# Interleaving key, value and gate tiles in the prompts' first-layer projection

## The diff under test

Three things, for the prompts in layer 0 alone: the order of the tiles becomes four key or value tiles, then one gate tile, eight times over; the weight blocks are loaded in the order in which that needs them (k0, g0, k1, v0, g1, v1 in place of k0, k1, v0, v1, g0, g1); and the broadcast of the gate row to all partitions with its copy out of PSUM, in group P, stands ahead of tile 18 in place of tile 6. The multiplications that fold the gate row into the output weights stand ahead of tiles 31, 33, 35 and 37. No tile, load or store is added or taken away.

```diff
--- before.py
+++ after.py
@@ -1045,7 +1045,7 @@
                     held = {}
                     order = a_groups(g, l)
                     for at, (part, blk, n, across) in enumerate(order):
-                        if g == "P" and at == 6:
+                        if g == "P" and at == (18 if l == 0 else 6):
                             gate(g, l)
                         if (part, blk) not in held:
                             held[part, blk] = weights()
@@ -1271,6 +1271,10 @@
                     for blk in range(nblk):
                         for n in range(2 * (ntok // 512) if across else 8):
                             out.append((part, blk, n, across))
+                if l == 0 and g != "S":
+                    kv = [x for x in out if x[0] in "kv"]
+                    gates = [x for x in out if x[0] == "g"]
+                    out = [x for i in range(8) for x in kv[4 * i:4 * i + 4] + [gates[i]]]
                 if l == 1 and g != "S":
                     k, v = [[x for x in out if x[0] == part] for part in "kv"]
                     kv = k[:4] + [x for pair in zip(v, k[4:]) for x in pair] + v[4:]
@@ -1389,7 +1393,8 @@
                                     out_fill(g, l, 0)
                                 if l == 0 or g == "P":
                                     out_fill(g, l, 1)
-                            fill(d_evin if l == 0 else d_odin, base + blk * 256)
+                            col = (0, 1, 2, 6, 3, 4, 7, 5)[blk] if l == 0 and g != "S" else blk
+                            fill(d_evin if l == 0 else d_odin, base + col * 256)
                         if g == "S" or l == 0:
                             pool.wait_noted(((g, l, "proj"), "pe"))
                         if g == "S":
@@ -2267,9 +2272,9 @@
                     pieces = [] if s else [0, 1] if g == "P" else [1] if l == 0 else []
                     folds = [(j, part) for j in pieces for part in range(2)]
                     for at, (part, blk, n, across) in enumerate(a_groups(g, l)):
-                        if g == "P" and at == 6:
+                        if g == "P" and at == (18 if l == 0 else 6):
                             gate(g, l)
-                        if part == "g" and n % 2 == 1 and folds:
+                        if (part == "g" and n % 2 == 1 if l == 1 else at in (31, 33, 35, 37)) and folds:
                             fold_gate(g, l, *folds.pop(0))
                         if across:
                             c2, tb = divmod(n, 2)
```

## What the kernel has to compute

```python
def even_mixer(h, ctx_k, ctx_v, rope, filt, lam, lam_init, w_in, w_out, ...):
    hy_u, hy_g, q, k, v, df_g = jnp.split(h @ w_in, EV_SPLITS, axis=-1)
    ...                                   # Hyena branch: y_a
    new_k, new_v = k, v                   # 512 columns each, outputs in float32
    o = diff_attention(q, k, v, lam)
    o = rms_norm(o, subln_g) * (1.0 - lam_init)
    y_b = o.reshape(b, length, DF_HEADS * DF_DV) * jax.nn.silu(df_g)
    return jnp.concatenate([y_a, y_b], axis=-1) @ w_out, (new_k, new_v)
...
    xp = xp + gate_p * out_p              # gate_p is the "gate row" of the modulation
```

## Baseline

| what | us |
|---|---|
| median of 3 runs | 841.66 (839.25 to 843.66) |
| profiled execution, its own time | 840.24 |
| its span, core 1, the slowest | 838.8 |
| spans of the other prompt cores 3, 5, 7 | 836.8, 830.4, 835.8 |
| spans of the latent cores 0, 2, 4, 6 | 817.0, 821.0, 821.8, 814.3 |
| PE, DVE, ACT busy on core 1 | 700.7, 486.5, 438.9 |
| ACT idle before L1831 (copy to a slot), store of ndk or ndv came last, all of core 1 | 43.3 |

### Its profile

One profiled execution on the slowest core, in us unless ns is written; L12 is line 12 of the kernel. 1 busy time (PEld: TensorE's weight loads), 2 busy tenths in 40 slices (PEclk: granted clock), 3 DMA queues, 4 the chain that ended last, 5 costly groups with the idle time before them and its releaser, 6 DMA issues.

```text
span 838.8 us, 14582 instructions; the slowest of 8 cores (814.3 to 838.8 us)
## 1 busy us (share of the span) xinstructions
PE 700.7 (84%) x4848; PEld 399.8 (48%) x4848; DVE 486.5 (58%) x920; ACT 438.9 (52%) x922; POOL 138.4 (17%) x108
## 2 busy tenths in 40 slices
PE   1269999997786988999988859889898989898883
PEld 0134444465634654444567336635644554553451
DVE  1564766783327985758753258843543663570575
ACT  2703579431355856554522368569545538844542
POOL 3000020120022421201210044202005411010000
PEclk9999999998997999999999979999998999999998
DMA  8991993689725007665889260039734006594012
GB/s 175 244 147 36 192 161 40 78 103 167 151 58 77 3 1 97 76 79 76 100 130 151 74 101 2 1 54 165 147 67 51 1 2 79 88 187 152 26 77 103
DMA packets 102363, 77.98 MB, mean 93 GB/s; under 512 B 3753, under 2 KB 97611, under 8 KB 102284
## 3 DMA queue, kind: packets, MB, share of 16 engines
q0 software_dynamic: 82240, 45.88, 43.3%
q1 hardware_dynamic: 20044, 31.10, 11.0%
HBM read 101.87 MB, written 20.97 MB: 146 GB/s over the span
## 4 chain that ended last, share of the span: by engine, by line
PE 51%; DVE 20%; ACT 11%; DMA 9%; issue 8%; DVEq 0%; ACTq 0%; POOLq 0%; POOL 0%; SPq 0%
PE pball L992 13%; PE pball L858 11%; PE pball L1211 10%; PE pball L1081 4%; DVE sb_region L2181 4%; DMA ndk<-sb_ring 4%; DVE sb_x L2544 3%; DMA ndv<-sb_ring 2%; ACT sb_region L1768 2%; DVE sb_region L2184 2%; ACT sb_region L1771 2%; DMA sb_x<-w_mod 2%; PE pball L1113 2%; PE pball L699 2%; PE pball L1167 1%
## 5 line engine op out<-in xcount | busy, mean ns | idle before, releaser
L1840 ACT ACTIVATE sb_region<-pball 128x1024 bf16<-128x1024 f32 x64 | 63.6, 1019 | 42.0 <-PE pball L1113 41.9
L992 PE MATMUL pball<-sb_hT,sb_wbuf 128*128 128x512 bf16 x320 | 74.0, 385 | 1.4 <-DVE sb_gate_bc L2525 1.4
L992 PE MATMUL pball<-sb_region,sb_wbuf 128*128 128x512 bf16 x320 | 74.1, 385 | 0.0
L1831 ACT COPY sb_ring<-pball 128x256 f32<-128x256 f32 x80 | 29.2, 372 | 76.6 <-DMA ndv<-sb_ring 21.9
L1211 PE MATMUL pball<-sb_wide,sb_ybuf 128*128 128x256 bf16 (+1 forms) x256 | 48.1, 332 | 10.9 <-DVE sb_x L2544 9.7
L992 PEld LDWEIGHTS pball<-sb_hT,sb_wbuf 128*128 128x128 bf16 x320 | 30.9, 99 | 38.7 <-issue 4.6
L992 PEld LDWEIGHTS pball<-sb_region,sb_wbuf 128*128 128x128 bf16 x320 | 31.0, 99 | 36.8 <-issue 2.7
L2095 DVE SCALAR_TENSOR_TENSOR sb_region<-sb_region,sb_vA 128x1024 f32<-128x1024 f32 x24 | 30.8, 1285 | 30.3 <-ACT sb_region L1700 30.3
L2450 DVE COPY sb_small<-pball 128x6 f32<-128x6 f32 x32 | 5.0, 157 | 74.5 <-PE pball L1167 74.5
L1167 PE MATMUL pball<-sb_region 128*128 128x130 bf16 x512 | 39.6, 236 | 9.9 <-DVE sb_ring L2472 9.7
L1646 ACT ACTIVATE sb_ring<-sb_x 128x1024 bf16<-128x1024 f32 (+1 forms) x32 | 33.1, 1035 | 27.9 <-DVE sb_x L2544 27.9
(11 more groups left out here) (208 smaller groups left out, 1523.3 us busy)
## 6 DMA issues: line engine op xcount, KB each, us to landing
sb_wbuf<-ev_w_in POOLq DMA_DIRECT2D x20, 512.0 KB, 8.5
sb_x<-xp SPq DMA_DIRECT2D x16, 512.0 KB, 8.4
y_p<-sb_x SPq DMA_DIRECT2D x16, 512.0 KB, 3.1
sb_wbuf<-od_w_in POOLq DMA_DIRECT2D x14, 512.0 KB, 7.3
sb_ring<-ev_w_in POOLq DMA_DIRECT2D x12, 512.0 KB, 8.8
sb_x<-w_mod POOLq DMA_DIRECT2D x4, 1024.0 KB, 34.5
sb_modw<-w_mod POOLq DMA_DIRECT2D x8, 512.0 KB, 6.3
sb_ring<-w_mod POOLq DMA_DIRECT2D x8, 512.0 KB, 7.4
```

What stands on the lines that cost most here:

```text
L992: mm = te.matmul(pb[b], wb[:, kc, c2 * 128:(c2 + 1) * 128], HT(*a.tag)[:, kc, tb * 512:(tb + 1) * 512], start=(kc == 0), stop=(kc == 7))
L1840: ac.activation(E[i % 8], pball[:, b * 512:(b + 2) * 512], AF.Exp, scale=a.scale).then_inc(*done("att_act", (a.tag, "E", i)))
```

## Measured

New time over old: 0.9939, so faster.

| what | before | after |
|---|---|---|
| median of 20 runs | 841.41 us | 836.84 us |
| ratio, 95% interval | | 0.9939 [0.9924, 0.9955] |
| span of the slowest core in the profiled execution | 838.8 (core 1) | 832.0 (core 7) |
| projection of P, cores 1, 3, 5, 7 | 60.2, 63.1, 55.0, 59.8; mean 59.5 | 54.5, 55.8, 56.1, 59.3; mean 56.4 |
| projection of Q, cores 1, 3, 5, 7 | 55.4, 55.9, 53.1, 55.1; mean 54.9 | 51.8, 51.8, 52.6, 52.2; mean 52.1 |

A forecast was written before the change was run, and what follows sets the result against it. The prompt cores' layer-0 projections were taken to bound the kernel, down to the latents' 822 us. P at 54.5 us (6 less) and Q at 52.5 (3 less) took 9 us off, giving 832.5 us, range 826 to 839.

The forecast's parts named there:

- The prompt cores set the end: Layer-0 projection: prompt cores end some 16 us after the latents, so time won there counts until the latents' 822 us.
- The store waits mostly go, 3 us left in P and 2 in Q: Layer-0 key and value tiles: of 14 us lost in P and 9 in Q, 3 and 2 remain.
- The second gate block waits 4 to 5 us for the buffer of the first: Each group: g1's load into g0's buffer needs about 7.9 us, only 3.6 us of value tiles between; 4 to 5 lost.
- The work itself, 46 us in each group: TensorE in P and Q: 16 key tiles of about 1.0 us, 16 value tiles of 0.90, eight gate tiles 15.5 together.
- The copy of the gate row costs about 1 us wherever it stands: Projection of P: the gate row's copy costs about 1 us at any place in the tile order.
- The sum: Both projections: P 46 + 3 + 4.5 + 1 = 54.5 us, Q 46 + 2 + 4.5 = 52.5, 9 us off the path.
- The case of weight loads landing late for the second key block and the first value block as well: k1 and v0 in each group: with g1, three waits of 5 us, kernel about 850 us; slower given 0.04.

## Afterwards

### Why it became faster by less than forecast

The main cause of the gain: four key or value tiles and a gate tile take 5.2 to 5.7 us of TensorE, about as long as a store needs to land (5.1 us in the median before), so most of each store is hidden behind that work. ScalarE's idle time behind stores in P fell from 21.3 to 6.7 us on core 1, the projection of P from 59.5 to 56.4 us and that of Q from 54.9 to 52.1 in the mean of the four prompt cores, 5.9 us in all, and the kernel from 841.4 to 836.8 us (ratio 0.9939 [0.9924, 0.9955]). With three quarters of the stored rows left out in the old order the two projections took 54.7 and 48.6 us, so the stores did hold them back there.

The new order is not the only way to the gain in P. There the order alone, with the gate row left ahead of tile 6, gave 55.1 and 56.3 us in two profiled executions, the later gate row alone 55.8, and both together 56.4 and 56.1. In Q, which has no gate row, the gain of 2.8 us is the order's; there the later row alone left 54.2 us, 0.7 under before with nothing changed in Q, which shows how far such means vary.

What takes back part of the gain: TensorE now stands 5.0 us in P and 4.7 in Q for the weights of the second gate block, g1, and then loses another 2.5 and 2.0 us at a lower clock. The forecast had the wait and left out the clock; that is the largest term it missed.

The forecast had 9 us, 6 in P and 3 in Q, and 832.5 us. Point by point:

- **The prompt cores set the end: right.** The latents end at 821.2 us at most in the profiled execution, and the prompt cores' span outside the two projections did not move (721 us in the mean of both traces).
- **The store waits mostly go, 3 us left in P and 2 in Q: right.** 2.4 us are left in P in the mean of the four cores, all at key tiles, and 1.0 to 1.8 us in Q, 1.4 in the mean.
- **The second gate block waits 4 to 5 us for the buffer of the first: right, with 4.5 us taken in the sum.** Measured 4.5, 4.6, 5.0 and 5.8 us in P, 4.4 to 4.8 in Q. The load of the value block v1 was issued right behind that of g1, and g1 was used 8.9 us after its issue on core 7, against the 7.9 us used in the sum. With the first tile of g1 put four value tiles later the wait was 1.5 us, the projections took 52.7 and 47.7 us, and the kernel 827.7 us (ratio to before 0.9822 [0.9772, 0.9872]). On the same chip the changed kernel with the gate row ahead of tile 6 took 833.4 us, its projections 55.1 and 52.3. So this wait and what follows it cost about 6 us there. That is more than the 4.6 us that the change gained in its own runs, and less than the 8.7 us that the new order gained on that chip (842.1 to 833.4 us).
- **What was left out: TensorE's clock behind that wait.** The sum took the new wait as 4.5 us and nothing more, so the clock stood in it at nothing, without a reason. The stretches of core 7 after the change (window, its length, busy us of PE, PEld, DVE, ACT and POOL, then PEclk, DMA share, GB/s) show it in the third column from the end:

```profile
213.50:219.30 5.80, 0.05 (x1) 0.00 (x0) 0.65 (x2) 0.37 (x1) 0.00 (x0) 0.92 1.20 179
219.40:222.60 3.20, 3.20 (x8) 1.10 (x9) 0.00 (x0) 0.00 (x0) 0.00 (x0) 0.50 0.87 135
222.70:227.40 4.70, 4.70 (x33) 3.71 (x32) 0.93 (x3) 1.71 (x4) 0.00 (x0) 0.74 0.11 33
227.50:239.00 11.50, 11.50 (x87) 8.30 (x86) 8.03 (x14) 4.54 (x11) 0.00 (x0) 1.00 0.30 100
```

  After 5.8 us without matmuls the clock is 0.50 of full speed (1.2 GHz) over the gate tile, 0.74 over the next four tiles together, and full (2.4 GHz) again from 227.5 us. The gate tile takes 3.57 us and not 1.89, the value tiles 4.84 and not 3.66: 2.9 us on top of the wait in P on this core. Over the four prompt cores it is 1.5 to 2.9 us in P, 2.5 in the mean, and 1.6 to 2.8 in Q, 2.0 in the mean. Where the wait was cut to 1.5 us the clock stayed at 1.00. The Trainium skill, "TensorE: Matmul & The Clock Gate", section "Part 1: The HAM clock gate (the "warmup" mystery)", describes a gate with these two rates, low after idleness and released by activity; the trace agrees in both levels.
- **The work itself, 46 us in each group: too long by 2.5 us.** At full clock a round of four key tiles and a gate tile takes 5.66 us and one of value tiles 5.22, eight rounds 43.5 us. Most of the difference is the same clock. The 15.5 us for eight gate tiles were read on core 1 behind a wait of 3.1 us for stores; on core 5 they took 13.98 us. Core 1 before (columns as above), in P, first after the wait for the gate row's copy, then over the first and the later gate tiles:

```profile
197.30:203.00 5.70, 5.67 (x32) 4.18 (x33) 1.91 (x5) 0.74 (x2) 0.88 (x1) 0.54 0.93 170
...
230.20:237.00 6.80, 6.80 (x25) 2.77 (x26) 5.81 (x9) 3.48 (x6) 0.00 (x0) 0.78 0.34 116
237.00:245.60 8.60, 8.60 (x41) 3.72 (x38) 0.47 (x1) 2.98 (x5) 0.00 (x0) 1.00 0.00 0
```

  So the trace of the kernel before already showed what a wait does to the clock.
- **The copy of the gate row costs about 1 us wherever it stands: wrong in its size and its reason.** Its matmuls take 2.0 us of TensorE in P, and its place mattered in the old order: there PE waited 3.3 to 4.6 us for the row's copy, because VectorE's copy stood behind tiles held up by stores, and the row moved by itself took 3.7 us off P and made the kernel 0.9965 [0.9941, 0.9990] of before. In the new order it gains nothing more: with the early row that order gave 0.9924 [0.9899, 0.9950], with the late one 0.9936 [0.9908, 0.9964] on the same chip. There PE waits only 0.6 to 1.7 us for the early row's copy: the two parts of the change remove the same wait, so their gains do not add.
- **The sum, in part right by luck.** P measured is 43.5 of work, 2.4 behind stores, 5.0 for g1, 2.0 for the row's matmuls and 2.5 at a lower clock, 55.4 against a stage of 56.4; 1.0 us is not assigned. The forecast had 46, 3, 4.5, 1 and nothing, 54.5, so P was 1.9 us too low. Q measured is 43.5, 1.4, 4.7 and 2.0, 51.6 against a stage of 52.1. The forecast 52.5 came near it because the work that was too long by 2.5 us made up for the clock that was left out. The sum also began from core 1 of one execution, 60.2 and 55.4 us, where the four cores' means were 59.5 and 54.9: another 1.2 us. From 8.6 us (5.7 and 2.9 before rounding), less 1.9 and 1.2 and with the 0.4 that Q came in lower, 5.9 us are left, as the stages show; the measured medians moved by 4.6 us.

The case of weight loads landing late for the second key block and the first value block as well, three waits in each group, did not come: no prompt core waited for either.

### What to carry to other kernels

When work that depends on a store's slot is interleaved with work that does not, count how long each weight block stays in its buffer in the new order: here a block in use over four rounds blocked the load of its successor, and one gate tile moved behind four more value tiles was worth about as much as the whole change. A wait that lowers the matrix clock costs the slow tiles behind it too, and a stage length read behind such a wait holds that cost already. And take a stage's length from all cores that set the end, not from the slowest one of a single execution.

### What the runs showed of the hardware

- A 128 KB store landed in 1.8 us in the median with no weight load beside it and in 6.6 us while GpSimd's loads took 81% of the DMA engines; cut to 32 KB it still took 5.0 us in that stretch. Over the four prompt cores the medians there were 5.4 to 6.6 us for 128 KB and 4.9 to 6.6 for 32 KB. The Trainium skill, "DMA: Bandwidth & Descriptors", section "Queues, rings and completion order", says that an engine takes packets from its queues in turn; the trace agrees in so far as the time hardly followed the store's own size, and no run here shows the turns themselves.
- After 5.8 us without a matmul the next 8 matmuls of 512 columns took 3.57 us in place of 1.89; after a wait of 1.5 us they took their normal time. The length of the wait alone does not decide it: in the kernel before, the key tile behind a wait of 3.3 us took 1.87 us on core 7 and its normal 1.03 on core 5.
